# A hybrid recurrent and attention block on eight cores: order of the first loads, transposes and modulation, and three piece buffers in the recurrent stage

## The diff under test

The small inputs come in two groups: `cT`, constants, `b_cols` and `g1col` first, the others after the first four x tiles. Their derived values for the recurrent stage are made at the end of stage a. TensorE takes modulation pieces 0 and 1 first, then transposes and pieces 2 to 5 in turn. x tiles 4 to 7 wait for piece 7 (before: piece 5). The gate weights come as four blocks of 256 columns, in the cast queue between pieces 5 and 8, the last two behind norm 8 and norm 10. Shift pieces 12 to 15 each wait for the norm that empties their buffer (before: for norm 16). The shift modulation stands after unit 27 (before: 29), the bias product after unit 30 (before: at the end). In the recurrent stage pieces have three buffers up to piece 13 (before: one), the v weights load in four parts behind A1 of block 6 (before: one load at block 3). The two scattered stores of gate vectors (2048 values of 4 bytes each) move from SyncE's queue (after block 3, and in stage c) to ScalarE's queue at the start of stages c and e.

```diff
-        wm_all = A.alloc([128, NM, 16, 128], BF16, off=R1 + 16384)
+        wm_all = [A.alloc([128, 16, 256], BF16, off=R1 + 16384 + i * 8192) for i in range(NM // 2)]
...
-        small_in = [(cst_f, t["consts"]), (identf, t["consts"][:, 0]), (cTt, t["cT"]), (g1c, t["g1col"]), (g2c, t["g2col"]), (rnnc, t["rnn_cols"]),
-                    (gqk, t["gqk"]), (ffnc, t["ffn_cols"]), (bcols, t["b_cols"])]
+        small_in = [(cTt, t["cT"]), (cst_f, t["consts"]), (bcols, t["b_cols"]), (g1c, t["g1col"])]
+        small2_in = [(rnnc, t["rnn_cols"]), (gqk, t["gqk"]), (g2c, t["g2col"]), (ffnc, t["ffn_cols"])]
         N_SMALL = 16 * len(small_in)
+        N_SMALL2 = 16 * len(small2_in)
...
             for tt in range(4):
                 load_x(tt)
-            e.wait_ge(s_adaw[5], s_adaw.landed(5))
+            for dst, src in small2_in:
+                e.dma_start(out=dst, in_=src).then_inc(s_small2, 16)
+            e.wait_ge(s_adaw[7], s_adaw.landed(7))
             for tt in range(4, 8):
                 load_x(tt)
...
                 if 4 <= i < 12:
                     e.wait_ge(a_ada, i - 3)
-                elif i == 12:
-                    e.wait_ge(a_xn, 16)
+                if i >= 12:
+                    e.wait_ge(a_xn, i + 1)
                 dst = piece4[i % 4] if i < 12 else piece_x[i % 4]
-                e.dma_start(out=dst, in_=ada_src(seg, part)).then_inc(s_adaw[i] if i < 12 else s_wm[i - 12], 16)
-            for i in range(8):
+                e.dma_start(out=dst, in_=ada_src(seg, part)).then_inc(s_adaw[i] if i < 12 else s_late[i - 12], 16)
+
+            def load_wm(i):
+                if i >= 2:
+                    e.wait_ge(a_xn, 4 + 2 * i)
+                c0 = 5120 + i * 256
+                e.dma_start(out=wm_all[i], in_=kcp(t["w_in"][:, c0:c0 + 256])).then_inc(s_wm[i], 16)
+            for i in range(6):
                 load(i)
-            for b in range(NM):
-                e.dma_start(out=wm_all[:, b], in_=kcp(t["w_in"][:, 5120 + b * 128:5120 + (b + 1) * 128])).then_inc(s_wm[b], 16)
+            load_wm(0)
+            load(6)
+            load_wm(1)
+            load(7)
+            load_wm(2)
+            load_wm(3)
             for i in range(8, 16):
                 load(i)
...
                 else:
-                    e.wait_ge(s_wm[i - 12], 32)
+                    e.wait_ge(s_late[i - 12], 16)
...
-                    e.wait_ge(s_wm[b], 16)
+                    e.wait_ge(s_wm[b // 2], 16)
...
+            def bias():
+                e.wait_ge(a_B, 2)
+                for i in range(NM // 2):
+                    cols = bank(3)[:, 64 * i:64 * i + 64].rearrange("p (b i) -> p b i", i=32)
+                    for kc in range(NKC):
+                        wide = wm_all[i][:, kc, :].rearrange("p (b j i) -> p j b i", j=4, i=32)
+                        ins = tiled(e, cols, Bc[:, kc, :], wide, kc == 0, kc == NKC - 1)
+                ins.then_inc(m_bias, 1)
             e.wait_ge(a_const, 2)
+            modulation(0)
+            modulation(1)
             for tt in range(4):
                 turn(tt)
-            for i in range(8):
-                modulation(i)
+                modulation(2 + tt)
+            modulation(6)
+            modulation(7)
             for m in range(NU):
                 raw(m)
                 if m < 12:
                     turn(4 + m)
-                if m == NU - 3:
+                if m == NU - 5:
                     for i in range(8, 16):
                         modulation(i)
-
-            e.wait_ge(a_B, 2)
-            for kc in range(NKC):
-                wide = wm_all[:, :, kc, :].rearrange("p b (j i) -> p j b i", i=32)
-                ins = tiled(e, bank(3)[:, 0:32 * NM].rearrange("p (b i) -> p b i", i=32), Bc[:, kc, :], wide, kc == 0, kc == NKC - 1)
-            ins.then_inc(m_bias, 1)
+                if m == NU - 2:
+                    bias()
...
-            e.activation(out=rtmp[:, 0:8], in_=rc[:, :, 7], func=AF.Exp, scale=-1.0).then_inc(a_rt, 1)
-            e.wait_ge(a_rt, 2)
-            e.activation(out=rtmp[:, 8:16], in_=rtmp[:, 0:8], func=AF.Ln, bias=1.0, scale=1.0).then_inc(a_rt, 1)
...
+            e.wait_ge(s_small2, N_SMALL2)
+            e.activation(out=rtmp[:, 0:8], in_=rc[:, :, 7], func=AF.Exp, scale=-1.0).then_inc(a_rt, 1)
+            e.wait_ge(a_rt, 2)
+            e.activation(out=rtmp[:, 8:16], in_=rtmp[:, 0:8], func=AF.Ln, bias=1.0, scale=1.0).then_inc(a_rt, 1)
...
             e.tensor_copy(out=SC, in_=scol.unsqueeze(2).to_broadcast([128, 16, 128])).then_inc(a_const, 1)
-            e.wait_ge(a_rt, 3)
-            e.tensor_scalar(out=rd[:, :, 0], in0=rtmp[:, 8:16], scalar1=-8.0, scalar2=None, op0=ALU.mult)
-            e.tensor_scalar(out=rd[:, :, 1], in0=rtmp[:, 8:16], scalar1=-4.0, scalar2=None, op0=ALU.mult)
-            e.tensor_scalar(out=rd[:, :, 2], in0=rc[:, :, 5], scalar1=0.5, scalar2=None, op0=ALU.mult)
-            e.tensor_scalar(out=rd[:, :, 3], in0=rc[:, :, 6], scalar1=0.5, scalar2=None, op0=ALU.mult)
-            e.tensor_scalar(out=gqs, in0=gqk[:, 0:1], scalar1=float(128 ** -0.5), scalar2=None, op0=ALU.mult).then_inc(a_const, 1)
-
...
+            e.wait_ge(a_rt, 3)
+            e.wait_ge(s_small2, N_SMALL2)
+            e.tensor_scalar(out=rd[:, :, 0], in0=rtmp[:, 8:16], scalar1=-8.0, scalar2=None, op0=ALU.mult)
+            e.tensor_scalar(out=rd[:, :, 1], in0=rtmp[:, 8:16], scalar1=-4.0, scalar2=None, op0=ALU.mult)
+            e.tensor_scalar(out=rd[:, :, 2], in0=rc[:, :, 5], scalar1=0.5, scalar2=None, op0=ALU.mult)
...
+        pieces_b = [piece_b] + [A.alloc([128, 2, D], BF16, off=V1_OFF + i * 8192) for i in range(2)]
+
+        def slot_b(a):
+
+            return (a % 3, a // 3) if a < 14 else (0, a - 9)
+
         def pool_b(e):
             def load(k):
                 if k == 2:
                     e.wait_ge(m_bias, 1)
+                    e.wait_ge(m_mm, NU)
                 if k >= 6:
                     c, j = divmod(k - 6, 3)
                     e.wait_ge(b_pe, 12 * c + LAST_OF_W1[j] + 1)
                 e.dma_start(out=wring[k % 6], in_=kcp(t["w_in"][:, w1list[k]:w1list[k] + 128])).then_inc(s_w1[k], 16)
 
             def load_piece(a):
-                if a:
-                    c, i = divmod(a - 1, 2)
-                    e.wait_ge(b_pe, b_done(c, f"A{i}"))
+                i, use = slot_b(a)
+                if a < 3:
+                    e.wait_ge(a_ada, 16)
                 else:
-                    e.wait_ge(a_ada, 16)
-                e.dma_start(out=piece_b, in_=ada_src(2 + a // 8, a % 8)).then_inc(s_pb, 16)
+                    before = a - 3 if a < 14 else {14: 12, 15: 14}[a]
+                    e.wait_ge(b_pe, b_done(before // 2, f"A{before % 2}"))
+                e.dma_start(out=pieces_b[i], in_=ada_src(2 + a // 8, a % 8)).then_inc(s_pb[i], 16)
             load(0)
             load(1)
+            load_piece(0)
             e.dma_start(out=wab, in_=t["wa_bd"]).then_inc(s_wab, 16)
             e.dma_start(out=wxb, in_=t["wx_bd"]).then_inc(s_wxb, 16)
-            load_piece(0)
             for k in range(2, 6):
                 load(k)
+            load_piece(1)
+            load_piece(2)
             for c in range(8):
                 if c < 6:
                     load(3 * c + 6)
-                load_piece(2 * c + 1)
-                if c < 6:
+                    load_piece(2 * c + 3)
                     load(3 * c + 7)
-                if c < 7:
-                    load_piece(2 * c + 2)
+                if c < 5:
+                    load_piece(2 * c + 4)
                 if c < 6:
                     load(3 * c + 8)
-                if c == 3:
-                    e.dma_start(out=wv0, in_=kcp(t["w_in"][:, 4096:4608])).then_inc(s_wv, 16)
+                else:
+                    load_piece(c + 8)
+                if c == 6:
+                    e.wait_ge(b_pe, b_done(6, "A1"))
+                    for i in range(4):
+                        e.dma_start(out=wv0[:, 4 * i:4 * i + 4], in_=kcp(t["w_in"][i * 512:(i + 1) * 512, 4096:4608])).then_inc(s_wv, 16)
...
-                    ada_mms(e, bank(2 * p), piece_b, a % 8, True, True).then_inc(b_pe, 1)
+                    i, use = slot_b(a)
+                    e.wait_ge(s_pb[i], 16 * (use + 2))
+                    ada_mms(e, bank(2 * p), pieces_b[i], a % 8, True, True).then_inc(b_pe, 1)
...
-                if c == 3:
-                    e.wait_ge(b_gate, 2)
-                    e.dma_start(out=gate_scr[0].rearrange("(b p) -> p b", p=128), in_=modcols[2], allow_slow_non_contiguous=True).then_inc(s_gate, 16)
...
-                    e.wait_ge(s_wv, 16)
+                    e.wait_ge(s_wv, 64)
...
         def act_c(e):
+            e.wait_ge(b_gate, 2)
+            e.dma_start(out=gate_scr[0].rearrange("(b p) -> p b", p=128), in_=modcols[2], allow_slow_non_contiguous=True).then_inc(s_gate, 16)
...
-                    elif what == ("ada", 15):
-                        e.wait_ge(c_gate, 1)
```

(40 more changed lines are left out.)

## The computation

```python
mod = silu(c) @ w_ada + b_ada                         # (6 * 2048)
shift1, scale1, gate1, shift2, scale2, gate2 = split(mod, 6)
h = rms_norm(x, g_norm1) * (1 + scale1) + shift1
p = h @ w_in                                          # (2048, 9216)
x_rnn, gate_rnn, q, k, v, gm_rnn, gm_sb = split(p)    # 1024 x5, 2048, 2048
xr = causal_depthwise_conv(x_rnn)                     # width 4
hr = rg_lru(xr)                                       # two block-diagonal gates, scan over time
y_rnn = (gelu(gate_rnn) * hr) @ w_proj_rnn
y_sb = stick_breaking_attention(rms(q), rms(k), v) @ w_proj_sb    # 8 heads of 128
merged = sigmoid(gm_rnn) * y_rnn + sigmoid(gm_sb) * y_sb
x = x + gate1 * (merged @ w_out)
h2 = rms_norm(x, g_norm2) * (1 + scale2) + shift2
x = x + gate2 * ((gelu(conv3(up_gate)) * up_val) @ w_down)        # up: 2 x 6144 columns
```

## Where the time went without the edit

| what | value |
|---|---|
| median of 3 runs | 3941.91 us (3935.35 to 4257.81) |
| profiled execution, its own time | 3971.26 us |
| span in the profile, slowest core (4) | 3969.6 us |
| spans of the eight cores | 3890.8 to 3969.6 us |
| mean granted TensorE clock, core 4 | 0.970 |
| TensorE busy over the span | 3664.7 us (92%) |
| VectorE, ScalarE busy | 1757.4 us (44%), 1245.6 us (31%) |
| TensorE busy in 0 to 50, 50 to 100, 100 to 150, 150 to 200, 200 to 250 us | 3.73, 10.53, 24.50, 37.04, 47.01 us |
| TensorE busy in 500 to 600 us | 71.80 us |

### Profiler output for the unedited kernel

How to read it: one execution, slowest core, us unless ns; L and a number is a source line. 1 busy time by engine, 2 the same in 40 slices (tenths; PEclk the granted TensorE clock), 3 DMA queues, 4 the chain that set the end, 5 groups by cost and what they waited for, 6 DMA issues and landing times.

```text
span 3969.6 us, 52219 instructions; the slowest of 8 cores (3890.8 to 3969.6 us)
## 1 busy us (share of the span) xinstructions
PE 3664.7 (92%) x17456; PEld 1655.3 (42%) x17456; DVE 1757.4 (44%) x2517; ACT 1245.6 (31%) x1871; POOL 267.4 (7%) x295
## 2 busy tenths in 40 slices
PE   1699979999889979989999999999999999999999
PEld 0343434444334434434444444444444444444444
DVE  0424535455455531212556666666666651111111
ACT  2324435288777861000333222222222220000000
POOL 1011100000000000010000000000000001010100
PEclk8899989999999989999999999999999999999999
DMA  8989996311677679797634333333333459979661
GB/s 165 201 145 151 137 135 125 46 18 30 109 132 137 123 132 154 129 163 150 163 117 77 64 64 64 67 64 64 64 64 67 66 125 203 177 143 212 117 131 50
DMA packets 446879, 451.15 MB, mean 114 GB/s; under 512 B 123168, under 2 KB 366112, under 8 KB 440224
## 3 DMA queue, kind: packets, MB, share of 16 engines
q0 software_dynamic: 335664, 218.65, 43.1%
q1 hardware_dynamic: 76944, 187.23, 16.2%
q10 hardware_dynamic: 34016, 41.95, 3.3%
HBM read 561.52 MB, written 104.87 MB: 168 GB/s over the span
## 4 chain that ended last, share of the span: by engine, by line
PE 81%; DMA 10%; issue 2%; DVE 2%; ACT 2%; ACTq 1%; another core or an unknown queue 0%; SPq 0%; POOL 0%; DVEq 0%; POOLq 0%
PE ps L1611 28%; PE ps L215 24%; PE ps L1947 16%; PE ps L970 7%; DMA arena<-w_in 4%; DMA arena<-w_ada 2%; DMA arena<-x 2%; PE ps L1002 1%; PE ps L1005 1%; PE ps L993 1%; PE ps L1020 1%; DMA t_scr<-arena 1%; DMA arena<-tr_scr 1%; DMA arena<-w_proj_rnn 1%; ACTq L1970 0%
## 5 line engine op out<-in xcount | busy, mean ns | idle before, releaser
L215 PE MATMUL ps<-arena 128*128 128x512 bf16 (+1 forms) x4992 | 1110.2, 385 | 65.2 <-DMA arena<-w_in 46.4
L1611 PE MATMUL ps<-arena 128*128 128x512 f16 x5264 | 1139.5, 380 | 13.5 <-ACT arena L1712 11.6
L1611 PEld LDWEIGHTS ps<-arena 128*128 128x128 f16 x5264 | 515.4, 98 | 637.4 <-issue 18.7
L215 PEld LDWEIGHTS ps<-arena 128*128 128x128 bf16 (+1 forms) x4992 | 491.1, 99 | 673.1 <-issue 110.5
L1947 PE MATMUL ps<-arena 128*128 128x512 bf16 x3072 | 669.7, 381 | 12.7 <-DVE arena L1981 6.7
L970 PE MATMUL ps<-arena 128*128 128x512 bf16 x1792 | 503.8, 384 | 21.7 <-DMA arena<-w_proj_rnn 13.8
L1947 PEld LDWEIGHTS ps<-arena 128*128 128x128 bf16 x3072 | 301.7, 98 | 380.5 <-issue 21.7
L1732 DVE TENSOR_TENSOR arena<-ps,arena 128x512 f32<-128x512 f32 x376 | 260.0, 692 | 196.6 <-PE ps L1611 167.2
L1981 DVE TENSOR_TENSOR arena<-ps,arena 128x512 f32<-128x512 f32 x64 | 43.9, 686 | 584.8 <-PE ps L1947 552.5
L1732 DVE TENSOR_TENSOR arena<-arena 128x1024 f16<-128x1024 f16 (+2 forms) x290 | 257.4, 902 | 7.4 <-ACT arena L1685 1.4
L970 PEld LDWEIGHTS ps<-arena 128*128 128x128 bf16 x1792 | 173.5, 99 | 202.0 <-issue 35.4
(11 more groups left out here) (146 smaller groups left out, 2310.2 us busy)
## 6 DMA issues: line engine op xcount, KB each, us to landing
arena<-w_ada POOLq DMA_DIRECT2D x48, 1024.0 KB, 16.2
arena<-w_up POOLq DMA_DIRECT2D x48, 1024.0 KB, 13.3
arena<-w_down POOLq DMA_DIRECT2D x96, 512.0 KB, 11.3
arena<-x SPq DMA_DIRECT2D x32, 1024.0 KB, 13.7
arena<-w_in POOLq DMA_DIRECT2D x48, 512.0 KB, 11.1
act_scr<-arena SPq DMA_DIRECT2D x96, 256.0 KB, 2.4
tr_scr<-arena SPq DMA_DIRECT2D x32, 512.0 KB, 9.6
arena<-tr_scr SPq DMA_DIRECT2D x64, 256.0 KB, 5.9
```

Of the source, the lines that this page charges most:

```text
L215: ins = e.matmul(out_ap, lhsT=lhs(k), rhs=rhs(k), start=(k == 0), stop=(k == n - 1))
L1611: ins = e.matmul(out_ap, lhsT=lhs[:, kc, :], rhs=rhs[:, kc, :], start=(first and kc == 0), stop=(kc == 7), skip_group_check=True)
```

## Forecast, written ahead of the run

The first stage was taken as bound by DMA, then TensorE, and recurrent units, waits aside, as PE-bound. The terms 28 + 32 - 1 = 59 us gave 3883 us, 8 in 10 between 3848 and 3922.

## On the chip

Change in run time: -1.6%.

| | before | after |
|---|---|---|
| median, us | 3938.63 | 3874.57 |
| range of the runs, us | 3925.43 to 4257.81 | 3868.56 to 4542.05 |
| ratio, 95% interval | | 0.9837, 0.9807 to 0.9868 |
| span of the slowest core in the profile, us | 3969.6 | 3866.6 |

The account below looks back on a forecast made before the run.

Parts of the forecast that it names:

- First stage, 28 us: Before the first recurrent unit: earlier modulation start, together with the earlier bias product, was to take 28 us off this stage.
- the last x tile at 170 us: First stage: holding back half the weight and shift transfers, earlier modulation and longer weight rows bring the last tile to 170 us.
- The shift pieces bind next: End of the first stage: after x, shift pieces set the time; modulation starts near 243 instead of 269 us.
- The terms of that sum: First-stage DMA: all of x, pieces and blocks take 222 us, and 7 MB of raw stores add 24.
- the earlier bias product: End of the first stage: moving this product earlier was counted within the 28 us gain; no separate size given.
- Recurrent stage, 32 us: Recurrent stage: three buffers, the moved gate store and the later v block remove nearly all waits, 32 us.
- The two costs in the fifth channel block: Recurrent stage: PE waited 12.14 us for ScalarE, held by a reload behind the gate store, and 15.12 us for a piece.
- The 7 us wait for the second `w_ada` piece: Recurrent stage: PE's 6.96 us wait for the second piece was among those to be nearly all removed.
- The second gate store: Gate store moved to ScalarE's queue: it lies off PE's path there; no size given.
- The gate store at attention's start, and the v block: Attention start: the store beside the first loads may return a few us; in the slow case it collides with the v block.

## Review

### Why the prediction was right, and where its steps missed

The prediction was a gain of 59 us, to 3883 us; the kernel went from 3938.6 to 3874.6 us, a gain of 64 us, ratio 0.9837. **The cause of the gain is the removal of waits on DMA in three places:** behind an earlier last x tile the first recurrent unit starts 23 us earlier (278.8 to 255.7 us, median core), the recurrent stage is 35 us shorter (418.1 to 383.0 us), and late in attention TensorE waits about 10 us less for VectorE (18.5 to 8.1 us), which itself waited for rows of scratch; about half of these 10 us came back when the scattered store was put ahead of those rows again. The new first stage with everything else as before gave a ratio of 0.9938 (24 us), everything else with the old first stage 0.991 (35 us): together 60 of the 64 us, so the two parts add up within their intervals.

Point by point:

1. *First stage, 28 us; measured 23.* The prediction put the last x tile at 170 us instead of 196. The transposes of that tile in fact began at 151 us instead of 195.6: it gained 45 us, not 26, since x was no longer what set its time: the chain of waits of after has no x transfer beyond 108 us on the slowest core (129 us on any), and behind that TensorE works through its raw units and transposes. With two weight blocks, and so the shift pieces behind them in the queue, no longer held back behind x, the x transfers stayed in the chain until 155 to 165 us and the last transposes began at 181 us; with the four first transposes ahead of the modulation they began at 161 us. So holding back is worth 30 us at the tile and 16 us at the first recurrent unit; the order on TensorE, which frees piece buffers early, is worth 10 and 7 us. In before TensorE also waited 15 to 25 us for gate weights on the way to that tile; without the holding back it did so on no core, and yet the tile stood at 181 us, so those waits were not what set its time. The 16 and 7 us are the whole 23, though the two groups of small inputs and the longer rows of the weight blocks were not tried alone.
2. *The shift pieces bind next, with the shift modulation near 243 us; too late, and only partly so.* It started at 211 us and its last piece came at 226 us. The terms of that sum make 246 us: each queue's time per MB (8.4 and 3.4 us), as if the queues ran one after the other. But the packets of the two queues overlap (65.5% and 38.2% of the sixteen engines' time in the first 229 us of after, DMA shares up to 1.17 in windows of 40 us), and the cast queue took 7.1 us per MB in this stage. The kind of limit was right: TensorE waited 10.3 us (median) for those pieces. Without the holding back it waited for none.
3. *Where 22 of the tile's 45 us went.* 10.3 us are those piece waits. 6.0 us are the bias product, 7.9 us in place of 1.93: four weight blocks in buffers of their own turned 64 matmuls of 256 columns into 256 of 64, with a pause of 3.5 to 5.8 us inside on every core. 2.4 us are a longer wait for ScalarE's shift additions (3.95 in place of 1.58 us). The last 3 us are matmuls that ran slower after the waits: on the slowest core 48 of them took 11.75 us, where 96 took 20.89 in a stretch at full granted clock, and that window of 40 us had a granted clock of 0.79. The prediction had booked the earlier bias product as a gain; the product and the additions behind it cost 8.4 us more instead. This was its one term of the wrong sign.
4. *Recurrent stage, 32 us; measured 35.* The two costs in the fifth channel block (the reload of raw values behind the scattered gate store, and a piece of `w_ada` that came late) were named rightly and are separate. With both gate stores alone put back the stage is 12.7 us longer on two of the four cores read and the same on the other two; with one piece buffer and the early v block put back it is 11.8 us longer. Both together make it 23.4 us longer. The single buffer by itself did not make that piece late, as in the same kernel no other piece but the second was waited for; how much of it three buffers would have covered without the later v block was not tried.
5. *The 7 us wait for the second `w_ada` piece of the recurrent stage was put down to the single buffer; this step was wrong.* With three buffers and the old first stage all cores still waited for it, 6.1 to 11.9 us. With one buffer and the new first stage most cores waited not at all. What changed is how fast it lands: 27 us from its issue in before, 19 us with the new first stage and everything else as before (medians). The weight blocks ahead of it in the queue also got a head start, 3.4 us before the first recurrent unit in after (255.83 against 259.22 us) where the old first stage had 0.9 (275.25 against 276.13 us), but that is less than the wait. And one core of before, whose first recurrent unit came 14 us ahead of any other core's, had its piece in 19.3 us and no wait, with a head start of 1.1 us. What makes the piece land faster stays open.
6. *The second gate store was counted as worth nothing, since only its new place was looked at.* Its old place was late in attention, in front of VectorE's loads. There TensorE's waits for VectorE fell by 10 us, from 18.5 to 8.1, and with both gate stores moved back 5 of them returned (12.7 us). This term was left out; what took the other 5 us away was not found.
7. *The gate store at attention's start, and the v block, might return a few us.* They did not show: on the slowest core attention's first loads from w_in were waited for 3.8 us in after and 4.3 us in before, though the store took 25.3 us to land there.

The 59 us were thus near 64 because misses cancelled: 5 us too much in the first stage, 3 too little in the recurrent one, and 5 to 10 us left out in attention. That they cancelled is luck. Another 10 us or so between the two profiles from the v product to the output projection, and 7 in the MLP's second half, belong to no part of the change that the runs could name; the two profiles ran at different granted clocks (0.970 to 0.979 and 0.981 to 0.992), and the timed medians don't show them.

### What to carry to other kernels

Among transfers that start a kernel, give the queues first to what the busiest engine needs in order, and hold the rest behind its progress; here that was worth 16 us, but 14 of the 30 us won at the last tile were lost again, mostly where the held-back transfers became the next thing waited for, so that limit has to be priced too, with the queues overlapping. A tiny scattered store is a long transfer: put it on a queue on which nothing urgent follows, and look for every place where the old one stood. Before splitting a buffer, count what that does to the instructions that read it as a whole.

### What the runs showed of the hardware

- A store of 8 KB as 2048 values of 4 bytes held up its queue. The DMA view of before, 1389 to 1400 us, has 2137 packets, 2066 of them under 512 B, and this row:

```profile
q1 hardware_dynamic: 2113, 0.11, 60.2%
```

  Sixteen engines were 60% busy for 11 us with 0.11 MB. By the Trainium skill, "DMA: Bandwidth & Descriptors", section "Rules for kernel authors", a non-contiguous last dimension becomes one descriptor per element; the trace agrees with its 2066 small packets. In after the second store, near 1800 us, took 11.0 to 12.6 us to land, and the first one, beside the first loads of attention, 13.9 to 25.3 us over the cores.
- Whether such a delay costs time is a matter of slack. With both stores put back, in one and the same execution, 29.08 us in which ScalarE waited for the reload cost TensorE 12.06 us on one core, and 15.82 us cost it nothing on another.
- The pause inside the bias product stands behind the 171st of 256 matmuls on all eight cores of all six kernels that have this product in four blocks (3.5 to 5.8 us in after, 1.0 to 6.7 us over all of them), and TensorE then waits for nothing that the profile shows. Its cause was not tried.
